# Projection units 2.6 gathers apart in the first expert stage, and picks passed in two groups of ranks

**Trace summary.** How to read it: one execution, slowest core, us unless ns; L and a number is a source line. 1 busy time by engine, 2 the same in 40 slices (tenths; PEclk the granted TensorE clock), 3 DMA queues, 4 the chain that set the end, 5 groups by cost and what they waited for, 6 DMA issues and landing times.

```text
span 3523.0 us, 27436 instructions
## 1 busy us (share of the span) xinstructions
PE 2567.8 (73%) x9080; PEld 1052.4 (30%) x9080; DVE 2030.3 (58%) x4740; ACT 541.2 (15%) x1185; POOL 1964.9 (56%) x2096
## 2 busy tenths in 40 slices
PE   8884896578767887688766767477756765666787
PEld 7752653243213431243213321142113211111111
DVE  4437869666657575666446565666656566444300
ACT  3432443111112121111101000100010000000000
POOL 1002324556566566666466566666665666666665
PEclk9996998789988999798988889789988888888899
DMA  7405868989999999999799899989999899999998
GB/s 254 143 24 211 276 237 320 372 316 366 363 395 380 344 373 387 378 362 386 294 389 356 334 353 372 374 327 376 363 394 340 335 354 368 378 373 372 364 379 325
DMA packets 354989, 1181.05 MB, mean 335 GB/s; under 512 B 41840, under 2 KB 72064, under 8 KB 354592
## 3 DMA queue, kind: packets, MB, share of 16 engines
q0 software_dynamic: 296432, 1078.21, 80.8%
q1 hardware_dynamic: 57264, 96.90, 8.0%
q10 hardware_dynamic: 1152, 4.19, 0.3%
HBM read 1157.20 MB, written 21.42 MB: 335 GB/s over the span
## 4 chain that ended last, share of the span: by engine, by line
PE 21%; POOL 17%; issue 17%; another core or an unknown queue 17%; DVE 11%; DMA 9%; ACT 3%; SPq 0%; ACTq 0%; DVEq 0%; POOLq 0%
POOL ring L902 17%; PE y_psum L983 5%; DVE ring L1368 4%; PE tile_psum L1136 4%; DMA ring<-in_peer_v_dram,picks_T 3%; DMA ring<-in_peer_u_dram,picks 3%; PE tile_psum L1115 2%; PE b_bank L937 2%; PE y_psum L937 2%; PE tile_psum L1078 1%; PE tile_psum L1079 1%; PE tile_psum L1060 1%; DMA zgs_scr<-final_row 1%; DVE arena L1425 1%
## 5 line engine op out<-in xcount | busy, mean ns | idle before, releaser
L983 PE MATMUL y_psum<-ring,spread 128*32 128x512 f32 x4096 | 1339.9, 666 | 477.6 <-DMA ring<-in_peer_v_dram,picks_T 360.8
L1368 DVE CUSTOM_DVE_ANT_0 ring<-ring,h_psum 128x1024 f32<-128x1024 f32 x1024 | 1231.0, 1217 | 727.7 <-DMA ring<-in_peer_u_dram,picks 611.6
L902 POOL DMA_INDIRECT ring<-in_peer_u_dram,picks x1024 | 973.2, 950 | 860.9 <-DVE dots L1368 270.1
L902 POOL DMA_INDIRECT ring<-in_peer_v_dram,picks_T x1024 | 966.7, 944 | 572.0 <-issue 269.1
L983 PEld LDWEIGHTS y_psum<-ring,spread 128*32 128x32 f32 x4096 | 259.9, 116 | 1442.6 <-DMA ring<-in_peer_v_dram,picks_T 718.1
L1136 PE MATMUL tile_psum<-w_q,arena 128*128 128x512 f32 x512 | 250.2, 636 | 60.7 <-issue 48.0
L937 PE MATMUL b_bank<-ring 128*128 128x384 f32 (+1 forms) x464 | 169.9, 510 | 4.6 <-DMA ring<-in_w_units_dram 4.6
L1136 PEld LDWEIGHTS tile_psum<-w_q,arena 128*128 128x128 f32 x512 | 102.0, 201 | 199.7 <-issue 181.8
L1226 ACT COPY spread<-zero 128x8 f32<-128x8 f32 (+1 forms) x104 | 21.5, 207 | 883.9 <-remote 574.8
L1115 PE MATMUL tile_psum<-w_out,arena 128*128 128x512 f32 x256 | 123.8, 628 | 24.2 <-ACT arena L1310 17.4
L1396 DVE SCALAR_TENSOR_TENSOR res<-res,stat_e,final_row 128x1024 f32<-128x1024 f32 x8 | 10.3, 1283 | 214.2 <-ACT stat_e L1243 193.6
(11 more groups left out here) (243 smaller groups left out, 2309.7 us busy)
## 6 DMA issues: line engine op xcount, KB each, us to landing
ring<-in_w_units_dram SPq DMA_DIRECT2D x42, 512.0 KB
ring<-in_peer_u_dram,picks POOLq DMA_INDIRECT x1024
ring<-in_peer_v_dram,picks_T POOLq DMA_INDIRECT x1024
arena<-in_w_units_dram SPq DMA_DIRECT2D x28, 512.0 KB, 3.9
ring<-in_w_q_T_dram SPq DMA_DIRECT2D x16, 512.0 KB, 3.6
res<-in_w_units_dram SPq DMA_DIRECT2D x14, 512.0 KB
arena<-tok_scr SPq DMA_DIRECT2D x7, 768.0 KB
w_q<-in_x_dram SPq DMA_DIRECT2D x8, 512.0 KB, 9.5
```

Of the source, the lines that this page charges most:

```text
L902: pool.indirect_dma_start(ring[:, j], None, tables[kind], bass.IndirectOffsetOnAxis(ap=at, axis=0)).then_inc(filled[j], 16)
L983: last = nc.tensor.matmul(y_ps[quad * STEPS:(quad + 1) * STEPS, half], lines[:, quad, at:at + STEPS], ring[:, j, half * BANK:(half + 1) * ...
L1368: nc.vector.tensor_tensor_reduce(out=ring[:, j], in0=ring[:, j], in1=h_ps[:], scale=1.0, scalar=0.0, op0=ALU.mult, op1=ALU.add, accum_out= ...
```

**Timings so far.**

- median of 3 runs: 3509.87 us (3501.89 to 3525.72)
- profiled execution: 3524.76 us, span 3523.0 us
- TensorE (matmul) busy: 2567.8 us, 73%
- VectorE busy: 2030.3 us, 58%
- GpSimd busy: 1964.9 us, 56%
- ScalarE busy: 541.2 us, 15%
- gathered through the GpSimd queue: 1078.21 MB of 1181.05 MB, 80.8% of the DMA engines' span
- HBM rate over the span: 335 GB/s
- mean granted TensorE clock: 0.881

**Reference program.**

```python
proj = rmsnorm(x) @ w_in          # causal convolutions, then two recurrent mixers, chunk by chunk
x = x + hybrid_mixer(...)
q = (rmsnorm(x) @ w_q).reshape(t, 8, 2, 128)
scores = einsum('thpd,pkd->thpk', q, sub_keys)
s1, i1 = top_k(scores[:, :, 0], 16); s2, i2 = top_k(scores[:, :, 1], 16)
top_s, top_c = top_k((s1[..., :, None] + s2[..., None, :]).reshape(t, 8, 256), 16)
idx = (e1 * 128 + e2)             # 8 heads x 16 picks = 128 experts of each token
act = gelu(einsum('td,tkd->tk', h, u_tab[idx]))
y = einsum('tk,tkd->td', gates * act, v_tab[idx])
out = rmsnorm(x + y)
```

**Change tried.** In stage 0 a unit starts every 76/29 = 2.6 gathers instead of every 4, and its later steps follow sooner. The picks of a tile are passed from VectorE to GpSimd in two groups, ranks 0 to 7 of all heads and then ranks 8 to 15, each right behind the reduction that makes it, and no longer behind the gates. The U rows are gathered in that order, and the dots are put at the same places as before. This holds in all stages. Three small edits come with it: the last two stores of the front stage go from the GpSimd queue to the SyncE queue with a semaphore of their own, two semaphores of the final norm become one, and in the prelude TensorE makes the row of norm weights before it transposes the picks.

```diff
+def pick_of(n):
+    half, n = n // (PEER_H * TOPK // 2), n % (PEER_H * TOPK // 2)
+    return n // (TOPK // 2) * TOPK + half * (TOPK // 2) + n % (TOPK // 2)
...
-    begin, taps, turn = (1, 5, 8) if e == 0 else (16, 8, 13)
+    begin, taps, turn = (1, 4, 6) if e == 0 else (16, 8, 13)
     for n in range(first, to):
         at = begin + (total - begin - turn - 3) * (n - first) // (to - first)
+        if e == 0:
+            at = begin + 76 * n // UNITS
...
+            for u in (UNITS - 2, UNITS - 1):
+                sp.wait_ge(frames_done, TURNED[u] + 1)
+                sp.dma_start(part["frames_out"](1, 1, u), frames[:, u % 2:u % 2 + 1, 0:width(u)]).then_inc(last_stored, 16)
...
-                if by_token(u):
+                if by_token(u) and u < UNITS - 2:
...
-                    if item == ("U", 0, 0):
-                        pool.wait_ge(s["picks_ready"], e + 1)
+                    if kind == "U" and n % (PICKS // 2) == 0:
+                        pool.wait_ge(s["picks_ready"], 2 * e + n // (PICKS // 2) + 1)
...
-                        at = picks[e % 2][:, n:n + 1]
+                        at = picks[e % 2][:, pick_of(n):pick_of(n) + 1]
...
                     turn_late_x()
+                    row_of(h_ps).then_inc(s["ffn_row_ready"], 1)
                     turn_picks(m)
-                    row_of(h_ps).then_inc(s["ffn_row_ready"], 1)
...
-                                                   op0=ALU.mult, op1=ALU.add, accum_out=dots[:, n:n + 1]).then_inc(used[j], 1)
+                                                   op0=ALU.mult, op1=ALU.add, accum_out=dots[:, pick_of(n):pick_of(n) + 1]).then_inc(used[j], 1)
...
-            def pass_picks(m):
-                dve.wait_ge(s["top_id_ready"], 2 * (m + 1))
-                nc.vector.tensor_copy(picks[m % 2][:].rearrange("p (h k) -> p h k", h=PEER_H), top_id).then_inc(s["picks_ready"], 1)
+            def pass_picks(m, half):
+                dve.wait_ge(s["top_id_ready"], 2 * m + half + 1)
+                ks = slice(half * TOPK // 2, (half + 1) * TOPK // 2)
+                nc.vector.tensor_copy(picks[m % 2][:].rearrange("p (h k) -> p h k", h=PEER_H)[:, :, ks], top_id[:, :, ks]).then_inc(s["picks_ready"], 1)
...
                     nc.vector.tensor_reduce(top_id[:, :, ks], chosen, AX_X, ALU.add).then_inc(s["top_id_ready"], 1)
+                    pass_picks(m, half)
                     share()
...
-                pass_picks(m)
```

More of the change, by code:

```diff
@@ L276, in scope, with front_stage @@
     return ctx, sb, ps, sem
-def front_stage(nc, A, part, fixed, keep, ch_scr, hn_scr, w_out, w_q, ring, wq_loaded, consts_loaded, tok_stored):
+def front_stage(nc, A, part, fixed, keep, ch_scr, hn_scr, w_out, w_q, ring, wq_loaded, consts_loaded, tok_stored, last_stored):
     ctx, sb, ps, sem = scope(nc)
@@ L587, in view, with tile_stage @@
     return flat.rearrange(f"p ({' '.join(names)}) -> p {' '.join(names)}", **dict(zip(names[1:], shape[1:])))
-def tile_stage(nc, A, part, fixed, keep, ch_scr, tok_scr, zgs_scr, hn_scr, out, w_out, w_q, ring, wq_loaded, consts_loaded, tok_stored):
+def tile_stage(nc, A, part, fixed, keep, ch_scr, tok_scr, zgs_scr, hn_scr, out, w_out, w_q, ring, wq_loaded, consts_loaded, tok_stored, last_stored):
     ctx, sb, ps, sem = scope(nc)
@@ L725, in tile_stage @@
             "picks_turned", "picks_T_ready", "x2_copied", "gelu_ready", "coef_ready", "coef_turned",
-            "coef_T_ready", "spread_ready", "y_copied", "resid_ready", "res_mean", "res_logged", "res_r_ready",
+            "coef_T_ready", "spread_ready", "y_copied", "resid_ready", "res_mean", "res_r_ready",
             "out_ready", "out_stored")}
@@ L823, in body @@
                         for j in range(2):
-                            sp.wait_ge(tok_stored[j], stored_before(by_token, j, UNITS))
+                            sp.wait_ge(tok_stored[j], stored_before(by_token, j, UNITS - 2))
+                        sp.wait_ge(last_stored, 32)
                     if m:
@@ L884, in body @@
                     j = slot_of(item, e)
-                    if item == ("U", 0, 0):
-                        pool.wait_ge(s["picks_ready"], e + 1)
[L887 to L891, removed]
+                    if kind == "U" and n % (PICKS // 2) == 0:
+                        pool.wait_ge(s["picks_ready"], 2 * e + n // (PICKS // 2) + 1)
+                    if e == 0 and n == 0:
+                        pool.wait_ge(s["x_late_turned"], PART_TILES)
+                        for k in range(2):
+                            pool.wait_ge(tok_stored[k], stored_before(by_token, k, UNITS - 2))
+                        pool.wait_ge(last_stored, 32)
                     if item == ("V", 0, 1):
@@ L1239, in do @@
                                          accum_out=stat_e[:, 0:1]).then_inc(s["res_mean"], 1)
-                    act.wait_ge(s["res_mean"], e)
-                    nc.scalar.activation(stat_e[:, 1:2], stat_e[:, 0:1], ACT.Ln, bias=eps[:]).then_inc(s["res_logged"], 1)
-                    act.wait_ge(s["res_logged"], e)
+                    act.wait_ge(s["res_mean"], 2 * e - 1)
+                    nc.scalar.activation(stat_e[:, 1:2], stat_e[:, 0:1], ACT.Ln, bias=eps[:]).then_inc(s["res_mean"], 1)
+                    act.wait_ge(s["res_mean"], 2 * e)
                     nc.scalar.activation(stat_e[:, 2:3], stat_e[:, 1:2], ACT.Exp, scale=-0.5).then_inc(s["res_r_ready"], 1)
@@ L1390, in do @@
                     if e > 1:
-                        dve.wait_ge(s["res_mean"], e - 1)
+                        dve.wait_ge(s["res_mean"], 2 * e - 3)
                     nc.vector.tensor_copy(y[:], x2[:]).then_inc(s["x2_copied"], 1)
@@ L1685, in program @@
         tok_stored = [ctx.enter_context(nc.semaphore(f"tok_stored{j}")) for j in range(2)]
-        front_stage(nc, A, part, fixed, keep, ch_scr, hn_scr, w_out, w_q, ring, wq_loaded, consts_loaded, tok_stored)
-        tile_stage(nc, A, part, fixed, keep, ch_scr, tok_scr, zgs_scr, hn_scr, out, w_out, w_q, ring, wq_loaded, consts_loaded, tok_stored)
+        last_stored = ctx.enter_context(nc.semaphore("last_stored"))
+        front_stage(nc, A, part, fixed, keep, ch_scr, hn_scr, w_out, w_q, ring, wq_loaded, consts_loaded, tok_stored, last_stored)
+        tile_stage(nc, A, part, fixed, keep, ch_scr, tok_scr, zgs_scr, hn_scr, out, w_out, w_q, ring, wq_loaded, consts_loaded, tok_stored, last_stored)
 _OUT = ((1, SEQ, D), "float32")
```

**After the run.** The edit cost 1.4% of the run time.

The changed kernel takes 3563.32 us (3547.59 to 3577.56) against 3517.95 us for the kernel before: 1.0138 of it, 95% interval 1.0113 to 1.0162. It is slower by 1.4%, some 48 us. (Times are medians of ten runs; the ratio is that of the means, 3564.53 and 3516.17 us.) The profiled execution has a span of 3562.6 us, that of the kernel before 3523.0 us, so these two are 40 us apart.

A forecast was written before the change was run, and what follows sets the result against it. It took the change to act in stage 0 (290 to 660 us), with gathers setting the pace behind it. Terms: -10 + 40 - 22 - 12 = -4 us, perhaps 3 us more from the clock; predicted 3503 us, range 3470 to 3532.

The forecast's parts named there:

- the price of the nine units: Stage 0, ahead of the last scores: nine units bring 52 us, 10 to 12 us fill idle time, costing about 40 us.
- The way to slower that was named: Stage 0: no unit finds idle time and tile 1's mixer waits on stores; middle grows 65 us, time about 3535 us.
- The shorter end of the stage: End of stage 0: units stored long before, only the load of some 22 us stays behind the picks; 22 us off.
- The earlier picks: Stage 0: opening gathers start about 10.5 us earlier, counted 10 us off; the 12.5 us wait at the stage turn goes too.
- The better clock: Stage 0: denser TensorE work runs at a better clock than in the sparse tail, perhaps 3 us more.

**Why the prediction was wrong.**

**The main cause.** The change put nine more projection units ahead of the last scores of the stage that it acts on (stage 0), and with them the time went from 3517.95 to 3563.32 us, 1.0138 of the kernel before. With those nine alone put back behind the scores, and all else kept, the kernel took 3526.24 us, 1.0009 of the kernel before. Ahead of the scores these units lengthen the stretch in which TensorE sets the pace; behind them they had run beside the top-k, where VectorE sets it (49.4 of 50 us busy before) and TensorE has room. After the change TensorE was full from 540 to 590 us and then idle for 81 us.

A page of the Trainium skill, Perfetto Trace Analysis, section Optimization Strategy, says that where the most-contended engine changes over time, interleaving those regimes may help. The trace agrees from the other side: the changed kernel pulled the two regimes apart, and its TensorE stood idle for 81 us beside a busy VectorE.

**The step that failed: the price of the nine units.** The prediction took them for 52 us of TensorE's work, let 10 to 12 us of it fill idle time, and so charged 40 us. The last scores ended 73 us later. From the first unit's matmuls to the end of the last scores, before and then after (us, busy us of TensorE, its weight loads, VectorE, ScalarE and GpSimd, then granted clock, DMA share, GB/s):

```profile
310.91:520.43 209.52, 190.75 (x729) 119.04 (x730) 165.28 (x362) 96.64 (x159) 68.63 (x73) 0.95 0.77 257
```

```profile
305.74:593.79 288.05, 250.11 (x911) 149.62 (x912) 172.35 (x376) 134.27 (x204) 72.04 (x76) 0.95 0.63 206
```

TensorE's work in this stretch grew by 59 us and its idle time by 19 us, from 18.8 to 37.9 us; less the 5 us of earlier start, these make the 73 us. So no idle time was filled, and more was made. The prediction had read the room from one stretch, 390 to 440 us, with 43.4 of 50 us of work; from 440 to 490 us TensorE was already full before (50.00 of 50 us), and 18.8 us were all the room there was. Of these, 2.6 us were waits for weights, and nearly all the rest waits for results of VectorE and ScalarE. In the changed kernel the waits for weights behind the first unit's came to 27 us. The weights were late because SyncE asked for those of a later unit behind the stores of earlier ones; asked for by ScalarE, 16 us of these waits went and the last scores came 16 us earlier (577.8 in place of 593.8 us), though the time fell only from 3563.32 to 3556.62 us (ratio 1.0102). With three quarters of the nine units' products left out, 35 us of TensorE work, the last scores came 24 us earlier, and the time was 3555.73 us (ratio 1.0113). The intervals of these two runs overlap that of the changed kernel, so how the loss divides between the units' work and their waits stays open.

**How the loss reached the end.** VectorE also makes the dot products that free the eight ring slots. It stood 50.9 us in all at the top-k for late scores (13.7 us before), GpSimd waited up to 41.7 us for a slot, and by 700 us 32 of 178 gathers were missing. At 1.5 us for a gather that is 48 us, as measured. (In the two profiled executions, which are 40 us apart, some 25 were still missing at 3300 us, worth 38 us.) The prediction summed along the stage's chain and did not count gathers. On that chain the last scores came 73 us later, the top-k behind them took 7 us less (84.5 for 91.8 us) and the turn to the next mixer 27 us less, so the next mixer (that of tile 2) started 39 us late. With the nine units back behind the scores that mixer started 14 us earlier than in the kernel before, yet no gather was gained by 700 us (178 in both) and the time stayed the same (1.0009): the gathers, and not this mixer's start, go with the time.

The Trainium skill, TensorE: Matmul & The Clock Gate, in its section on the architectural detail of the array, says that ScalarE and VectorE take their instructions strictly in order. The 37 us wait with dot products behind it in the order of the program fits.

**The way to slower that was named: half right.** It had units that find no idle time, and so it was, and the mixer of tile 1 waiting on stores, 65 us in all and a time of about 3535 us. The waits that grew were TensorE's for weights, and the scores came 73 us later. By the prediction's own sum 65 us in place of 40 give some 3531 us, which lies inside its range of 3470 to 3532 us: the range left no room for more.

**The shorter end of the stage: right.** 22 us were forecast from no longer waiting for the last stores before the next tile is loaded. From the gates (the last step of the top-k) to the mixer it went from 44 to 17 us, 27 us off.

**The earlier picks: right in kind, too large.** The two groups were counted at 10 us at the opening and 12 us at the stage turn. The first gather did go out 9.5 us earlier, but the first unit, which waits for its weights, started only 5 us earlier. The 12.5 us wait for picks at the turn did vanish, but GpSimd waited for slots there instead (up to 4.6 us at a time), and a wait inside the same turn must not be added to the 22 us a second time. With the old spacing and everything else kept, the kernel took 3505.21 us, 0.9983 of the kernel before, with an interval (0.9951 to 1.0014) that includes no change; the denser spacing without the groups took 3579.09 us, 1.0172. So the groups may be worth some 6 to 12 us, and the runs do not prove that they are worth anything.

**The better clock: not isolated.** The 3 us that were added for it are shown by no run. The nine units did run at a higher granted clock ahead of the scores (0.93 from 490 to 540 us and 1.00 from 540 to 590 us) than behind them in the kernel before (0.83 and 0.75 from 540 to 590 and 590 to 640 us), but the mean over the whole execution was 0.881 before and 0.879 after.

**Still open:** how much the density of the first 20 units costs by itself. With only those dense, the last scores still ended 17 us later than with the old spacing (530.6 and 513.5 us), and 1.0009 against 0.9983 lies within the two intervals.

**What to carry to other kernels.**

Work that was moved ahead of a dependency was paid in full here, where the engine's gaps were waits for other engines' results and for late data, so look at what ended the idle time before counting it as room. Leave spare work of one engine beside the stretch that another engine bounds; here nine units ran almost free behind the scores and cost about 45 us ahead of them (ratios 1.0009 and 1.0138). Where a transfer stream sets the rest of the kernel, count its issues from its first one up to a fixed time; here the missing ones times their pace came nearer to the loss than the chain of one stage.

**What was not expected of the hardware.**

In these rows the granted clock is a mean between 0.50 (1.2 GHz) and 1.00 (2.4 GHz). Units with gaps between them ran slower matmuls. TensorE's timeline of the kernel before, a unit (L937) among other work and one alone in the tail of the stage:

```profile
461.82 5.33 PE L937 MATMUL y_psum<-ring 128*128 128x384 f32 x16
...
549.06 7.47 PE L937 MATMUL y_psum<-ring 128*128 128x384 f32 x16 [6.08 <-DMA ring<-in_w_units_dram]
```

The same 16 matmuls took 5.3 us in a stretch at 1.00 (440 to 490 us) and 7.5 us in one at 0.83 (540 to 590 us), in which TensorE waited between units. Ahead of the scores the nine units got a faster clock (0.93 from 490 to 540 us and 1.00 from 540 to 590 us in the changed kernel), and still the time grew with them there.
